# Modulation of both layers on four column blocks side by side, with three weight loads always under way

**Trace summary.** How to read it: one execution, slowest core, us unless ns; L and a number is a source line. 1 busy time by engine, 2 the same in 40 slices (tenths; PEclk the granted TensorE clock), 3 DMA queues, 4 the chain that set the end, 5 groups by cost and what they waited for, 6 DMA issues and landing times.

```text
span 4125.5 us, 52308 instructions
## 1 busy us (share of the span) xinstructions
PE 3007.1 (73%) x18524; PEld 1628.9 (39%) x18524; DVE 2676.5 (65%) x6304; ACT 1043.7 (25%) x2490; POOL 2333.8 (57%) x2218
## 2 busy tenths in 40 slices
PE   7888677867967876677777767866786787675646
PEld 4335334623633543444345333522452345242402
DVE  0333865876686587648668765876587658764764
ACT  0111322232231223213222312242224121312121
POOL 0000676477467547535763776577647764775465
PEclk9999787978988888788788998878887888797858
DMA  6654999999999999898999999999999999999998
GB/s 253 229 181 167 394 395 395 398 391 390 410 390 399 404 378 375 330 373 343 405 401 373 361 405 395 410 395 407 398 406 392 405 399 385 394 373 354 352 342 331
DMA packets 361988, 1513.43 MB, mean 367 GB/s; under 512 B 44888, under 2 KB 47064, under 8 KB 341216
## 3 DMA queue, kind: packets, MB, share of 16 engines
q0 software_dynamic: 316480, 1151.48, 72.1%
q1 hardware_dynamic: 39056, 301.71, 18.5%
q10 hardware_dynamic: 6192, 56.91, 3.7%
HBM read 1490.75 MB, written 21.22 MB: 366 GB/s over the span
## 4 chain that ended last, share of the span: by engine, by line
PE 28%; DVE 26%; DMA 23%; issue 10%; POOL 8%; ACT 3%; SPq 0%; DVEq 0%; ACTq 0%; POOLq 0%
DMA vbuf<-in_peer_v,idxs 14%; DVE ubuf L1222 8%; PE ACC L1507 6%; DMA ubuf<-in_peer_u,idxs 5%; PE B L1485 5%; POOL ubuf L558 4%; POOL vbuf L567 4%; PE ACC L1248 3%; PE B L1472 2%; PE B L1288 2%; DMA W<-in_w_big 1%; PE ACC L1513 1%; PE B L1263 1%; PE B L1295 1%; DVE J L1078 1%
## 5 line engine op out<-in xcount | busy, mean ns | idle before, releaser
L558 POOL DMA_INDIRECT ubuf<-in_peer_u,idxs x1088 | 1174.9, 1080 | 1248.1 <-issue 695.6
L1507 PE MATMUL ACC<-vbuf,diag 64*64 64x512 f32 x4096 | 1238.3, 717 | 641.2 <-DMA vbuf<-in_peer_v,idxs 504.1
L567 POOL DMA_INDIRECT vbuf<-in_peer_v,idxs x1088 | 1141.1, 1049 | 513.1 <-issue 305.3
L1222 DVE CUSTOM_DVE_ANT_0 ubuf<-ubuf,h2p 128x1024 f32<-128x1024 f32 x960 | 1145.5, 1222 | 259.2 <-DMA ubuf<-in_peer_u,idxs 258.7
L1509 PE MATMUL ACC<-vbuf,diag 64*64 64x512 f32 x4096 | 1238.1, 718 | 0.0
L1507 PEld LDWEIGHTS ACC<-vbuf,diag 64*64 64x64 f32 x4096 | 278.9, 152 | 1348.9 <-issue 603.6
L766 ACT ACTIVATE diag<-ident,a 128x128 f32<-128x128 f32 x1024 | 355.2, 394 | 1074.4 <-DVE a L1177 1031.8
L774 ACT ACTIVATE a<-a 128x2 f32<-128x2 f32 x544 | 110.4, 203 | 905.7 <-DVE a L1222 890.2
L1288 PE MATMUL B<-hT,W 128*128 128x128 f32 x2560 | 307.8, 283 | 19.9 <-DMA W<-in_w_big 15.6
L1288 PEld LDWEIGHTS B<-hT,W 128*128 128x128 f32 x2560 | 301.0, 199 | 50.4 <-issue 25.9
L1485 PEld LDWEIGHTS B<-hT,W 128*128 128x128 f32 x2560 | 293.8, 195 | 36.1 <-issue 32.0
(11 more groups left out here) (268 smaller groups left out, 3631.2 us busy)
## 6 DMA issues: line engine op xcount, KB each, us to landing
W<-in_w_big SPq DMA_DIRECT2D x110, 2048.0 KB, 10.6
ubuf<-in_w_ada ACTq DMA_DIRECT2D x16, 2048.0 KB, 8.4
ubuf<-in_peer_u,idxs POOLq DMA_INDIRECT x1088
vbuf<-in_peer_v,idxs POOLq DMA_INDIRECT x1088
vbuf<-in_w_ada ACTq DMA_DIRECT2D x8, 2048.0 KB, 8.1
W<-in_w_misc SPq DMA_DIRECT2D x10, 1056.0 KB, 8.6
J<-dram_mod SPq DMA_DIRECT2D x10, 1024.0 KB
J<-dram_mod SPq DMA_DIRECT2D x10, 512.0 KB
```

Source lines behind the costliest of these rows:

```text
L558: g.indirect_dma_start(out=ubuf[:, i % R, e % G, :], out_offset=None, in_=ins["peer_u"], in_offset=off).then_inc(u_in[e % SLOTS_UV], 16)
L567: g.indirect_dma_start(out=vbuf[:, v // G % R, v % G, :], out_offset=None, in_=ins["peer_v"], in_offset=off).then_inc(v_in[v % SLOTS_UV], 16)
L1222: last = V.tensor_tensor_reduce(row, row, h2s[u], 1.0, 0.0, ALU.mult, ALU.add, a4[:, i % R, 0, j:j + 1])
L1507: T.matmul(ACC[0][rows, :], diag[rows, i % R, j, rows], vbuf[rows, i % R, j, 0:512], start=first, stop=done, skip_group_check=True)
```

**Timings so far.**

- time, median of 3 (lowest to highest): 4114.63 us (4112.65 to 4120.27)
- profiled execution: its time, its span: 4127.26 us, 4125.5 us
- mean granted TensorE clock: 0.843
- busy in the span: PE, DVE, POOL, ACT: 73%, 65%, 57%, 25%
- DMA: read from HBM, mean rate: 1490.75 MB, 366 GB/s
- first gather issued: 421.30 us after the start of the span

**Computes.**

```python
mod = silu(c) @ w_ada + b_ada                     # (9, 1024) @ (1024, 6144)
sh1, sc1, g1, sh2, sc2, g2 = split(mod, 6)
h = rmsnorm(x, norm1_g) * (1 + sc1) + sh1
proj = h @ w_in
x = x + g1 * (mix(deltanet(proj), window_attention(proj)) @ w_out)
h2 = rmsnorm(x, norm2_g) * (1 + sc2) + sh2
x = x + g2 * peer(h2)      # per token: 128 experts, rows of two tables of 16384 x 1024
```

**Change tried.** A chunk of the weights now holds two of the eight contraction blocks for 2048 columns. Its matmuls go to four strips of 32 rows of one PSUM bank, one for each 512 columns (`ACC[b % 2][32 * q:32 * q + 32]`), with the nine conditioning rows padded to 32. So four chunks add up to one block of 2048 columns (`MODS`, three blocks per layer); VectorE, transposes and stores run once per block. The buffers still hold three chunks; load n+3 is issued when chunk n has been multiplied, and no longer waits for a store or a transpose. The biases and gains of a layer are loaded ahead. SyncE holds the loads of unit 0's `W` until the first chunk has been multiplied.

```diff
@@ sync
+                if u == 0:
+                    sp.wait_ge(mod_ps, 1)
+                    settle()
...
-                            for even_odd in mod_out:
-                                sp.wait_ge(even_odd, 16 * 5 if u == 0 else 8 * MB * L)
-                                settle()
+                            sp.wait_ge(mod_out[layer], 16 * MODS)
+                            settle()
@@ scalar, modulation
+                def store(b):
+                    l, j = divmod(b, MODS)
+                    act.wait_ge(mod_sb, b + 1)
+                    dst = outs["mod"][l, :, 2048 * j:2048 * j + 2048].rearrange("c (q n) -> q c n", q=4)
+                    act.dma_start(dst, modrow[b]).then_inc(mod_out[l], 16)
...
                 for n in range(L * MB):
-                    if n:
-                        store(n - 1)
-                    if n and n + 2 < L * MB:
-                        act.wait_ge(mod_ps, n)
-                        if n >= 2:
-                            act.wait_ge(mod_out[n % 2], 16 * (n // 2))
-                            act.wait_ge(modT_sb, min(FIRST, n - 1) if n <= MB else FIRST + min(FIRST, max(n - 1 - MB, 0)))
-                        load(n + 2)
+                    if n and n % 4 == 0:
+                        store(n // 4 - 1)
+                    if n == FIRST:
+                        edges(1)
+                    if n + 3 < L * MB:
+                        act.wait_ge(mod_ps, n + 1)
+                        load(n + 3)
                     yield
@@ vector, modulation
-                    last = V.tensor_tensor(row, ACC[n % 2][0:9, :], row, ALU.add)
+                    b, part = divmod(n, 4)
+                    if part == 3:
+                        dve.wait_ge(mod_ps, n + 1)
+                        last = V.tensor_tensor(row, ACC[b % 2][:], row, ALU.add)
...
@@ tensor, modulation
-                    w = ada[n % 3].rearrange("p (k n) -> p k n", k=KC)
-                    for k in range(KC):
-                        last = T.matmul(ACC[n % 2][0:9, :], cT3[:, k, :], w[:, k, :], start=(k == 0), stop=(k == KC - 1))
+                    w = ada[n % 3].rearrange("p (k q n) -> p k q n", k=2, q=4)
+                    for i in range(2):
+                        k = 2 * part + i
+                        for q in range(4):
+                            last = T.matmul(ACC[b % 2][32 * q:32 * q + 32, :], cT3[:, k, :], w[:, i, q, :],
+                                            start=(k == 0), stop=(k == KC - 1), skip_group_check=True)
                     last.then_inc(mod_ps, 1)
```

More of the change, by code:

```diff
@@ L89 @@
 TURNED = 5
+MODS = 3
 LOWER, UPPER = slice(0, P // 2), slice(P // 2, P)
@@ L232, in trunk @@
         c_in, wa_in = sem("c_in"), [sem(f"wa_in{i}") for i in range(3)]
-        ba_in = [sem(f"ba_in{i}") for i in range(4)]
+        ba_in = [sem(f"ba_in{l}") for l in range(L)]
         c_silu, mod_ps, mod_sum, mod_sb = sem("c_silu"), sem("mod_ps"), sem("mod_sum"), sem("mod_sb")
@@ L281, in trunk @@
         ada = [b[:, 2 * i:2 * i + 2].rearrange("p a g d -> p (a g d)") for b, i in ((ubuf, 0), (ubuf, 1), (vbuf, 0))]
[L282 to L286, removed]
+        edge = vbuf[:, 2:4].rearrange("p a g d -> p (a g d)").rearrange("p (i n) -> p i n", i=8)
+        modrow = [edge[:, b, :] for b in range(L * MODS)]
+        modgain = [edge[:, L * MODS + l, :] for l in range(L)]
+        GAINS = {0: ("g1n", UPPER), 2: ("g2n", LOWER)}
+        cT = hz[:, 0:KC * 32]
         block = ctx.enter_context(nc.Block())
@@ L528, in _ @@
             clear(0)
-            for even_odd in mod_out:
-                pool.wait_ge(even_odd, 8 * MB * L)
+            for stored in mod_out:
+                pool.wait_ge(stored, 16 * MODS)
             for e in range(len(ROUNDS) * G + AHEAD_U):
@@ L784, in load, with edges @@
                     act.dma_start(ada[n % 3], ins["w_ada"][l, j]).then_inc(wa_in[n % 3], 16)
[L785 to L792, removed]
+                def edges(l):
+                    for j in range(MODS):
+                        src = ins["b_ada"][l, 2048 * j:2048 * j + 2048].rearrange("(q n) -> q n", q=4)
+                        act.dma_start(modrow[MODS * l + j], src.unsqueeze(1).to_broadcast([4, 32, 512])).then_inc(ba_in[l], 16)
+                    for name, rows in GAINS.values():
+                        src = ins[name][l].rearrange("(q n) -> q n", q=2)
+                        act.dma_start(modgain[l][rows], src.unsqueeze(1).to_broadcast([2, 32, 512])).then_inc(ba_in[l], 16)
@@ L794, in modulation @@
+                def store(b):
[3 more added lines that the diff above has]
+                    act.dma_start(dst, modrow[b]).then_inc(mod_out[l], 16)
                 for n in range(3):
                     load(n)
+                edges(0)
                 for n in range(L * MB):
-                    if n:
-                        store(n - 1)
@@ L805, in modulation @@
+                    if n + 3 < L * MB:
+                        act.wait_ge(mod_ps, n + 1)
+                        load(n + 3)
                     yield
-                store(L * MB - 1)
+                store(L * MODS - 1)
             act.wait_ge(const_in, 32)
@@ L841, in modulation @@
                 for n in range(L * MB):
[L842 to L845, removed]
-                    last = V.tensor_tensor(row, ACC[n % 2][0:9, :], row, ALU.add)
[L847 to L854, removed]
+                    b, part = divmod(n, 4)
+                    if part == 3:
+                        l, j = divmod(b, MODS)
+                        row = modrow[b]
+                        dve.wait_ge(ba_in[l], 16 * (MODS + len(GAINS)))
+                        dve.wait_ge(mod_ps, n + 1)
+                        last = V.tensor_tensor(row, ACC[b % 2][:], row, ALU.add)
+                        if j in GAINS:
+                            rows = GAINS[j][1]
+                            last.then_inc(mod_sum, 1)
+                            dve.wait_ge(mod_sum, len(GAINS) * l + list(GAINS).index(j) + 1)
+                            last = V.scalar_tensor_tensor(row[rows], row[rows], 1.0, modgain[l][rows], ALU.add, ALU.mult)
+                        last.then_inc(mod_sb, 1)
+                        if j == 0:
+                            dve.wait_ge(modT_ps, l + 1)
+                            V.tensor_copy(modT[:, l, :, :].rearrange("p (q g) c -> p g q c", q=4),
+                                          ACC[b % 2][:].rearrange("p (g q c) -> p g q c", g=4, q=4)[:, :, :, 0:9]).then_inc(modT_sb, 1)
                     yield
@@ L1240, in modulation @@
                 for n in range(L * MB):
-                    l, j = divmod(n, MB)
+                    b, part = divmod(n, 4)
+                    l, j = divmod(b, MODS)
                     pe.wait_ge(wa_in[n % 3], 16 * (n // 3 + 1))
-                    if n >= 2:
-                        pe.wait_ge(mod_sb, n - 1)
-                        pe.wait_ge(modT_sb, FIRST * ((n - 2) // MB) + min(FIRST, (n - 2) % MB + 1))
-                    w = ada[n % 3].rearrange("p (k n) -> p k n", k=KC)
-                    for k in range(KC):
-                        last = T.matmul(ACC[n % 2][0:9, :], cT3[:, k, :], w[:, k, :], start=(k == 0), stop=(k == KC - 1))
+                    if part == 0 and b >= 2:
+                        pe.wait_ge(mod_sb, b - 1)
+                        pe.wait_ge(modT_sb, (b - 2) // MODS + 1)
+                    w = ada[n % 3].rearrange("p (k q n) -> p k q n", k=2, q=4)
[4 more added lines that the diff above has]
+                                            start=(k == 0), stop=(k == KC - 1), skip_group_check=True)
                     last.then_inc(mod_ps, 1)
[L1250 to L1253, removed]
+                    if part == 3 and j == 0:
+                        pe.wait_ge(mod_sb, b + 1)
+                        for g in range(4):
+                            last = T.transpose(ACC[b % 2][:, P * g:P * g + P], modrow[b][:, P * g:P * g + P], ident[:])
                         last.then_inc(modT_ps, 1)
                     yield
-                pe.wait_ge(mod_sb, L * MB)
+                pe.wait_ge(mod_sb, L * MODS)
             def turn(src, banks, name, wait_for):
@@ L1594, in layout @@
     got = {
-        "xs": xs, "cT": c9.T.reshape(KC, P, 9).transpose(1, 0, 2).reshape(P, -1),
-        "w_ada": a["w_ada"].reshape(L, KC, P, 12, 512).transpose(0, 3, 2, 1, 4).reshape(L, 12, P, 4096),
+        "xs": xs, "cT": np.pad(c9, ((0, 23), (0, 0))).T.reshape(KC, P, 32).transpose(1, 0, 2).reshape(P, -1),
+        "w_ada": a["w_ada"].reshape(L, 4, 2, P, MODS, 2048).transpose(0, 4, 1, 3, 2, 5).reshape(L, MB, P, 4096),
         "b_ada": a["b_ada"], "g1n": a["norm1_g"], "g2n": a["norm2_g"], "gfin": a["final_norm_g"],
@@ L1613 @@
 }
-SCRATCH = {"xbuf": ((L + 1, UNITS, P, D), F32), "mod": ((L, 9, 6 * D), F32), "b_idx": ((P, EXPERTS), U32),
+SCRATCH = {"xbuf": ((L + 1, UNITS, P, D), F32), "mod": ((L, 32, 6 * D), F32), "b_idx": ((P, EXPERTS), U32),
```

**Outcome.** Run time went down by 1.3%.

The changed kernel takes 4064.37 us (median of 4 runs, 4054.94 to 4070.08) against 4117.45 us (4 runs, 4112.65 to 4124.22): a ratio of 0.9867, 95% interval 0.9845 to 0.9888, so it is faster by 46 to 64 us, clear of the noise but less than 2%. The forecast was 4024, in a range up to 4062. The profiled execution took 4067.00 us, its span is 4065.1 us, its mean granted clock 0.826.

The account below looks back on a forecast made before the run. TensorE was taken to set the end until the first gather at 421 us; from there gathers keep the DMA engines nine tenths busy. 4114.6 - 88 + 10 - 13 = 4024 us, 8 times in 10 between 3988 and 4062.

Parts of the forecast that it names:

- The sign: Whole kernel: the change makes it faster, chance 0.95; the same 0.02, slower 0.03.
- the largest term: Body of unit 0, before the first gather: 17 modulation chunks, each 5.2 us shorter, gain 88 us.
- the forecast gain of 91 us: Whole kernel: 88 us gained in unit 0's body, 10 given back to waits, 13 gained ahead of unit 0.
- The strips overlap like the quarters of the expert sum, and a chunk takes about 2.0 us.: Modulation matmuls: four strips start together, as four 64x64 quarters do; four groups at 0.48 us, chunk 2.0 instead of 7.2.
- The body of unit 0 gains 88 us less 10 for waits that show up.: Unit 0's body: 17 chunks gain 5.2 us each, 88 us; 10 go back to waits that the chunks hid.
- Ahead of unit 0 the norm starts at 44 instead of 57, a gain of 13.: Kernel start: with W held back the norm begins at 44 us instead of 57.05, 13 us gained.
- Holding back unit 0's W loads, said to be what slowed the third weight load, brings the first weights sooner.: Kernel start: the third chunk's load took 28.8 us because first W loads shared the engines; holding W is the 13 us gain.
- Whatever unit 0 gains moves the rest forward.: From the first gather on: gathers keep DMA engines nine tenths busy, the change touches nothing, so unit 0's gain carries through.

**Why the prediction was wrong.**

The sign and the largest term were right; the time, 4064.4 where 4024 had been forecast, lay above the range, because the start of the kernel was forecast as a gain and became a loss. Of the forecast gain of 91 us, 53 came.

**Main cause of what was measured.** The four strips shorten a chunk of the modulation from 6.98 to 1.9 us in most of unit 0, and that is worth some 74 to 81 us there. The five loads of biases and gains for each layer, now written as 4 or 2 column blocks of 32 copies, occupy only a few DMA engines, stop ScalarE's queue ahead of the weight loads, and cost about 33 us of it. With all matmuls but the first contraction block put back on one strip, the kernel took 4144.1 us in one run, a ratio of 1.0044 to the kernel before on that chip instead of 0.9867, and the first gather came 81 us later, at 436.60 instead of 355.64. With the same loads, at the same place, written as 128 or 64 rows, the ratio to the kernel before fell from 0.9867 to 0.9788 (0.9767 to 0.9809): 0.0079 x 4120 = 33 us, an estimate that the two intervals leave open by some 12 us either way. In the traces 24.2 us of it show at the first gather (331.49 instead of 355.64).

**Each step.**

- *The strips overlap like the quarters of the expert sum, and a chunk takes about 2.0 us.* Right for the 14 of 24 chunks that took 1.85 to 1.93 us; the others took 2.3 to 3.6. The Trainium skill's page "TensorE: Matmul & The Clock Gate", part 3, says that outputs on distinct 32-row strips run concurrently and gives 2.38 times for three strips. The trace agrees that they run side by side, with 6.98 / 1.9 = 3.7 times for four; no run here has three.
- *The body of unit 0 gains 88 us less 10 for waits that show up.* Nearly right as a sum, 78 us forecast and 79.2 - 6.1 = 73 measured from the first norm to the first gather, but not evenly. Up to the eighth chunk nothing was gained, 6.1 us were lost; behind it 79.2 us were gained, although a wait of 11.3 us for a weight load came up there. With the five loads written as 128 or 64 rows this stretch took 281.9 us where it had taken 364.3 before, a gain of 82.
- *Ahead of unit 0 the norm starts at 44 instead of 57, a gain of 13.* This is the step that failed: the norm started at 64.45, a loss of 7.4, 20 us off. The forecast looked at who shares the engines with the third weight load and took W's absence as the gain. It did not look at the five loads that the change puts between the third and the fourth weight load. It put them at nothing, without a reason; the small bias loads of the kernel before, each issued in 0.3 to 0.6 us, gave no warning. The five issues took 31 us on ScalarE's queue, and the fourth weight load, without which the norm can't start, went out at 36.38 instead of about 17, when the first chunk had been multiplied. Layer 1's five, ahead of the eighth chunk, were not looked at either: with both sets written as rows the point behind that chunk came at 125.89 instead of 154.39, 28.5 us sooner.
- *Holding back unit 0's W loads, said to be what slowed the third weight load, brings the first weights sooner.* Not shown to be worth anything: with the five loads written as rows the third chunk starts at 26.76 with the hold and at 27.51 without it, the norm at 49.58 and 49.64. Without the hold the three weight loads are still issued ahead of W, which they were not before, so no run tests the hold in the old order. The engines then run at 380 to 434 GB/s in stretches of 8 us from 12 to 44 either way, so no idle engines are left to gain from there; the forecast 44 was some 5.5 us too early even without the slow loads.
- *Whatever unit 0 gains moves the rest forward.* Right. From the first gather to the end the profiled executions took 3704.2 us (before), 3709.5 (the change), 3701.9 (the loads written as rows) and 3705.7 (the matmuls on one strip), while the first gather moved between 331 and 437 us.

**How the loads do it.** The destination and the bytes were the same in both forms, 256 or 128 KB per load; only the outer dimension differed, 4 or 2 against 128 or 64. While the changed kernel issued layer 1's five, the mean busy share was 0.17 to 0.26 of the 16 engines, the work of three or four. For the same bytes the kernel with the loads written as rows has 128 packets of under 512 B more (44296 against 44168), as many as 16 engines for each of the ten loads would add over 4 or 2, if each engine ends its part with one small packet; that condition is inferred. Reading one row 32 times is not what was slow, as an estimate from two stretches shows: at 36 to 38 us of the changed kernel 0.26 x 16 = 4.2 busy engines moved 102 GB/s, 24 each, and at 28 to 36 us of the kernel with the loads as rows 0.99 x 16 = 15.8 moved 408, 26 each. The Trainium skill's page "DMA: Bandwidth & Descriptors", section "Rules for kernel authors", says that an outermost dimension of size c below 16 "confines the whole DMA to at most c engines"; the trace agrees, by the busy share and the packets. What needs these loads, or stands behind them, waits: with the loads issued from SyncE's queue the fourth weight load went out early, but the first gain's load of 128 KB took 21.3 us to issue, the second landed 25.5 us after its issue began, the norm started at 67.19, and the kernel took 4054.7 us; with the loads ahead of the weights on ScalarE's queue the first weights landed at 33 us instead of 13, and it took 4064.9 us. Moving them helps little; their shape is what counts. Which of the engines they use, why an issue stands still, and why the weight loads beside them are slow (all engines counted as busy from 44 to 48 us and moved 286 GB/s, where 433 were moved from 12 to 20), the traces do not show.

Of the 66 us by which the first gather moved, 53 are left in the medians. Behind it 5 us were lost, for which the traces show no cause; the rest is the spread between executions: the profiled one of before was 10 us above its median, the one of after 3 us, and the interval of the ratio reaches from 46 to 64 us. With the five loads written as rows the sum comes out as forecast, by luck in its parts: the first gather moves by 421.30 - 331.49 = 89.8 us where 91 had been put, of which 7.5 instead of 13 are ahead of the norm and 82 instead of 78 behind it.

**What to carry to other kernels.**

Read every transfer that a change adds, small ones too, for two things: what stands behind it in the same queue, and how many rows its outer dimension has. Here a broadcast written as 4 or 2 blocks of 32 copies, 1 MB in five loads, held up the 2 MB loads behind it and took 31 us to issue; written as 128 or 64 rows it took 3.6 us. And where TensorE's chunks became nearly four times faster, a wait of 11.3 us for a weight load came up in the body: forecast the first use of each load by the order in its queue.

**What the runs showed of the hardware.**

A chunk takes from 1.9 to 3.6 us in the new kernel: 14 of the 24 some 1.9, five 3.5 to 3.6, and five between, 2.3 to 2.8 us, at a mean granted clock of 0.66 to 0.84. The fourth and the eighth, behind 26 and 11 us without work for TensorE, are of the slow sort, and there the granted clock is at its lower level (0.50, 1.2 GHz); at 187 us, between the matmuls of the solve, it is 1.00 and a chunk takes 1.9. Stretches of the kernel after (columns as above, the clock third from the end):

```profile
57.70:61.30 3.60, 3.60 (x16) 0.57 (x16) 0.00 (x0) 0.00 (x0) 0.00 (x0) 0.50 0.25 105
150.00:153.50 3.50, 3.50 (x16) 0.52 (x16) 0.00 (x0) 0.00 (x0) 0.00 (x0) 0.50 0.63 267
187.10:188.90 1.80, 1.80 (x17) 0.36 (x15) 0.00 (x0) 0.58 (x1) 0.00 (x0) 1.00 0.98 419
```

So these two waits for loads cost again in the matmuls behind them, 1.7 us each. The first three chunks, 13 to 32 us, took 3.5 to 3.6 us too, at a granted clock shown as 1.00; what slows those stays open.
